# A second expert matrix kept beside the ring, the combination summed in PSUM over all lots, and the last right half in one piece

## What was changed

A second down matrix, of the last expert of the last lot but two, is loaded beside the ring, into `u`, at the same place in the order as the first. For that `u` must be free: the scaled copy of the tokens is no longer made, the tokens are moved from `h` itself, and `sel` holds the tokens' scale in place of ones. It is built from the sum and the product of the two positions of a token (`AWAY` becomes -2048 from -65536). `h` now stays as it is through all lots: the combinations of all lots accumulate in four PSUM banks, and VectorE adds them to `h` once, after the last lot. To free those banks, the down outputs use banks 0 and 1, and the experts of the first and last lot take turns in banks 2 and 3. The last lot's right half is loaded, multiplied, copied and combined in one piece.

```diff
...
-SPARE = (LOTS - 2) * FIRST + FIRST - 1
+SPARE = ((LOTS - 3) * FIRST + FIRST - 1, (LOTS - 2) * FIRST + FIRST - 1)
...
+        both = sb("both", [P, TT])
+        product = sb("product", [P, TT])
...
         def view(tile, a, shape):
...
-        resident = (spare[:, :], view(uT, D, [D]))
+        resident = {LOTS - 3: (u[:, 0, :], u[:, 1, :]), LOTS - 2: (spare[:, :], view(uT, D, [D]))}
...
-                A.plan(("expert", l, i), RING_ORDER[i % ARENA], 1 if i == SPARE else 2 if i < ITEMS - 2 else LOT)
+                A.plan(("expert", l, i), RING_ORDER[i % ARENA], 1 if i in SPARE else 2 if i < ITEMS - 2 else LOT)
...
         def sums(tt, a):
...
-            return bank[3 * tt] if a > HALF else bank[6 + tt]
+            return bank[4 + 2 * tt + a // HALF][:, a % HALF:]
...
         def split_lots(q, g):
...
-                    nc.scalar.activation(part[e], bank[4 + e][:, :], ACT.Copy).then_inc(sem("part_ready"), 1)
+                    nc.scalar.activation(part[e], bank[2 + e % 2][:, :], ACT.Copy).then_inc(sem("part_ready"), 1)
...
-            nc.scalar.activation(ys[:, 0, :], bank[4][:, :], ACT.Copy).then_inc(q.y0_ready, 1)
-            if by_column(q, g):
-                A.spent(act, q.key(g, LOT + 1))
-                nc.scalar.activation(ys[:, 1, FE:], bank[2][:, 0:FE], ACT.Copy).then_inc(q.y0_ready, 1)
+            nc.scalar.activation(ys[:, 0, :], bank[0][:, :], ACT.Copy).then_inc(q.y0_ready, 1)
...
         def route(dve, V, l, step):
...
         def pick(dve, V, q, n):
...
+            V.tensor_tensor(both[:, :], cur[:, :, 0], cur[:, :, 1], ALU.add)
+            V.scalar_tensor_tensor(out=product[:, :], in0=cur[:, :, 0], scalar=-1.0, in1=cur[:, :, 1],
+                                   op0=ALU.mult, op1=ALU.mult).then_inc(q.sel_step, 1)
+            dve.wait_ge(q.sel_step, n * 4 + 1)
             for tt in range(TT):
-                V.tensor_scalar(sel[:, tt, :], c("iota"), cur[:, tt, 0:1], None, ALU.is_equal).then_inc(q.sel_step, 1)
-                dve.wait_ge(q.sel_step, n * 3 + tt + 1)
-                V.scalar_tensor_tensor(out=sel[:, tt, :], in0=c("iota"), scalar=cur[:, tt, 1:2],
-                                       in1=sel[:, tt, :], op0=ALU.is_equal, op1=ALU.add).then_inc(q.sel_built, 1)
+                V.scalar_tensor_tensor(out=sel[:, tt, :], in0=c("iota"), scalar=both[:, tt:tt + 1], in1=c("iota"),
+                                       op0=ALU.subtract, op1=ALU.mult).then_inc(q.sel_step, 1)
+                dve.wait_ge(q.sel_step, n * 4 + tt + 2)
+                V.tensor_scalar(sel[:, tt, :], sel[:, tt, :], product[:, tt:tt + 1], st[:, 4 + tt:5 + tt],
+                                ALU.is_equal, ALU.mult).then_inc(q.sel_built, 1)
...
-        def dve_lots(dve, V, q, it0, some, ending=False):
+        def dve_lots(dve, V, q, it0, some):
...
-                if by_column(q, g):
-                    A.spent(dve, q.key(g, LOT))
-                    V.tensor_copy(ys[:, 1, 0:FE], bank[5][:, 0:FE]).then_inc(q.y1_ready, 1)
-                    cuts = ((0, HALF), (HALF, HALF + FE), (HALF + FE, D))
-                else:
-                    q.down_done(dve, g, it)
-                    V.tensor_copy(ys[:, 1, :], bank[5][:, :]).then_inc(q.y1_ready, 1)
-                    cuts = ((0, HALF), (HALF, D))
-                for i, (a, b) in enumerate(cuts):
-                    for tt in range(TT):
-                        dve.wait_ge(q.combined, it * 4 + 2 * q.pieces + (2 * i + tt + 1))
-                        dst = h[:, tt, a:b]
-                        V.tensor_tensor(dst, dst, sums(tt, a)[:, 0:b - a], ALU.add)\
-                         .then_inc(q.added, 1)
-                    if ending and g == LOTS - 1 and i == 0:
-                        dve.wait_ge(q.added, it * 4 + 2 * q.pieces + 2)
-                        V.memset(flags[:, 0:1], 0.0).then_inc(sem("left_added"), 1)
+                q.down_done(dve, g, it)
+                V.tensor_copy(ys[:, 1, :], bank[1][:, :]).then_inc(q.y1_ready, 1)
+
+        def summed(dve, V, l, early):
+
+            q, last = main[l], (LOTS * (l + 1) - 1) * 4
+            for hf in range(2):
+                for tt in range(TT):
+                    if early:
+                        dve.wait_ge(q.combined, last + 2 * hf + tt + 1)
+                    dst = h[:, tt, hf * HALF:(hf + 1) * HALF]
+                    V.tensor_tensor(dst, dst, sums(tt, hf * HALF)[:, 0:HALF], ALU.add).then_inc(q.added, 1)
+                if hf == 0 and early and l == DEPTH - 1:
+                    dve.wait_ge(q.added, 4 * l + 2)
+                    V.memset(flags[:, 0:1], 0.0).then_inc(sem("left_added"), 1)
+
...
         def keep_warm(n, o):
...
-                    ins = mm_(bank[2 + k // 4][:, (k % 4) * P:(k % 4 + 1) * P], u[:, tt, k * P:(k + 1) * P],
+                    ins = mm_(bank[2 + k // 4][:, (k % 4) * P:(k % 4 + 1) * P],
+                              h[:, tt, :].rearrange("p (d k) -> p k d", k=KD)[:, k, :],
...
-                if g and e >= 2:
-                    pe.wait_ge(q.added, (it - 1) * 4 + 2 * q.pieces + (e + 1))
+                if e >= 2:
+                    pe.wait_ge(sem("part_ready"), split_lots(q, g) * LOT + e - 1)
...
-                    ins = mm_(bank[4 + e][cg:cg + SLOTS, :].rearrange("p (w f) -> p w f", w=2),
+                    ins = mm_(bank[2 + e % 2][cg:cg + SLOTS, :].rearrange("p (w f) -> p w f", w=2),
...
-        def pe_combine(pe, q, g, it, a, b, banks_used):
+        def pe_combine(pe, q, g, it, a, b):
...
-                if banks_used:
-                    pe.wait_ge(q.added, it * 4 + 2 * q.pieces + (tt + 1))
-                mm_(sums(tt, a)[:, 0:b - a], wT[:, g % 2, tt * P:(tt + 1) * P], flat[:, a:b], True, True)\
-                    .then_inc(q.combined, 1)
+                mm_(sums(tt, a)[:, 0:b - a], wT[:, g % 2, tt * P:(tt + 1) * P], flat[:, a:b],
+                    q in main and g == 0, True, skip_group_check=True).then_inc(q.combined, 1)
...
         def pe_columns(pe, q, g, it):
...
-            right = q.weights(g, LOT + 1).rearrange("p (a e j n) -> p a e j n", a=2, e=LOT, j=2)
+            right = q.weights(g, LOT + 1).rearrange("p (e j n) -> p e j n", e=LOT, j=2)
...
             def down(o, w):
...
-            q.landed(pe, g, LOT, it)
-            down(bank[4], left).then_inc(q.y_done, 1)
-            pe.wait_ge(sem("third_quarter_landed"), 16 * LOT * (q.l + 1))
-            q.used(down(bank[5][:, 0:FE], right[:, 0]), g, LOT)
-            pe.wait_ge(q.w_ready, it + 1)
-            pe.wait_ge(q.y0_ready, it + q.pieces + 1)
-            pe_combine(pe, q, g, it, 0, HALF, False)
-            q.landed(pe, g, LOT + 1, it)
-            q.used(down(bank[2][:, 0:FE], right[:, 1]), g, LOT + 1)
-            pe.wait_ge(q.y1_ready, it + 1)
-            pe_combine(pe, q, g, it, HALF, HALF + FE, True)
-            pe.wait_ge(q.y0_ready, it + q.pieces + 2)
-            pe_combine(pe, q, g, it, HALF + FE, D, False)
+            for hf, w in enumerate((left, right)):
+                q.landed(pe, g, LOT + hf, it)
+                ins = down(bank[hf], w)
+                if hf:
+                    q.used(ins, g, LOT + 1)
+                else:
+                    ins.then_inc(q.y_done, 1)
+                    pe.wait_ge(q.w_ready, it + 1)
+                pe.wait_ge((q.y0_ready, q.y1_ready)[hf], it + 1)
+                pe_combine(pe, q, g, it, hf * HALF, (hf + 1) * HALF)
+            slot = q.key(g, LOT)
+            A.done(nc.tensor.matmul(bank[3][:, 0:T], ident, con[:, 0:T], start=True, stop=True), slot)
...
         def pe_lots(pe, q, it0, some):
...
-                if q in main and g == LOTS - 2:
-                    pe.wait_ge(sem("resident_landed"), 32 * (q.l + 1))
-                    downs[LOT - 1] = resident
+                if q in main and g in resident:
+                    pe.wait_ge(sem("resident_landed"), 64 * (q.l + 1))
+                    downs[LOT - 1] = resident[g]
                 for hf in range(2):
+                    if hf and g + 1 < LOTS:
+                        pe.wait_ge(q.w_ready, it + 2)
...
-                            ins = mm_(bank[4 + hf][ce:ce + SLOTS, :], hT[:, j, ce:ce + SLOTS],
+                            ins = mm_(bank[hf][ce:ce + SLOTS, :], hT[:, j, ce:ce + SLOTS],
...
-                    pe.wait_ge((q.y0_ready, q.y1_ready)[hf], it + (0 if hf else q.pieces) + 1)
-                    pe_combine(pe, q, g, it, hf * HALF, (hf + 1) * HALF, hf == 1)
+                    pe.wait_ge((q.y0_ready, q.y1_ready)[hf], it + 0 + 1)
+                    pe_combine(pe, q, g, it, hf * HALF, (hf + 1) * HALF)
...
-                if j == LOT:
-                    half = slot.rearrange("p (e j n) -> p e j n", e=LOT, j=2)
-                    for e in range(LOT):
-                        sp.dma_start(half[:, e], four[e, :, :, 0:HALF]).then_inc(landed, 16)
-                else:
-                    half = slot.rearrange("p (a e j n) -> p a e j n", a=2, e=LOT, j=2)
-                    for e in range(LOT):
```

(45 more changed lines are left out.)

## The computation

```python
h = x
for layer in range(2):
    u = rms_norm(h, norm_mix[layer])
    h = h + mixer(u, ...)                       # even or odd
    u = rms_norm(h, norm_ffn[layer])
    h = h + hier_moe(u, ...)
return rms_norm(h, norm_final)

def hier_moe(u, w_group, b_group, w_router, b_router, w_gate, w_up, w_down):
    # 256 tokens; 4 groups of 8 experts: the best group, then the top 2 of its experts, with gates
    glog = (uf @ w_group).astype(f32) + b_group
    gprob = softmax(glog); g_sel = argmax(glog); g_gate = gprob[g_sel]
    elog = (uf @ w_router + b_router)[group g_sel]
    top_p, top_i = top_k(softmax(elog), 2); top_p = top_p / sum(top_p)
    combine = one_hot(g_sel * 8 + top_i, 32) * (g_gate * top_p)
    def chunk(xc, cc):                          # w_gate, w_up: 32 x 1024 x 256; w_down: 32 x 256 x 1024
        h = silu(einsum('nd,edf->nef', xc, w_gate)) * einsum('nd,edf->nef', xc, w_up)
        h = h * cc[..., None]
        return einsum('nef,efd->nd', h, w_down)
```

## Baseline

| | |
|---|---|
| median time | 690.7 us |
| profiled execution, its span | 689.81 us, 688.0 us |
| TensorE matmul busy | 600.8 us, 87% |
| VectorE busy | 246.9 us, 36% |
| ScalarE busy | 122.4 us, 18% |
| DMA | 240.79 MB, mean 350 GB/s |
| adds into h from the combination (L725) | 68, together 44.6 us busy |
| chain that ended last | TensorE 56%, DMA 20%, issuing queue 16% |

### One profiled run, no edit

The page is one execution under the profiler, slowest core; times in us unless marked ns, Lnnn a source line. Parts: engine busy times, 40 slices in busy tenths (PEclk is TensorE's granted clock), DMA queues, the critical chain, the costliest instruction groups (busy, mean ns, idle before and its releaser), DMA issues.

```text
span 688.0 us, 9015 instructions
## 1 busy us (share of the span) xinstructions
PE 600.8 (87%) x3654; PEld 341.1 (50%) x3654; DVE 246.9 (36%) x738; ACT 122.4 (18%) x296; POOL 16.3 (2%) x18
## 2 busy tenths in 40 slices
PE   8999899999984959598999999999999894866894
PEld 6888546544441414142875874447533451423522
DVE  2545724544323224032210615526244440404023
ACT  3044615110000000002202423314200000000014
POOL 1320000000000000000100000000000000000001
PEclk9999999999998879799999999999999997979799
DMA  8996967599999999999994123669799999999995
GB/s 329 426 386 215 413 260 284 200 422 422 420 421 421 421 422 420 417 418 380 413 410 185 60 117 123 244 274 397 309 422 420 422 420 421 422 421 420 418 403 184
DMA packets 39427, 240.79 MB, mean 350 GB/s; under 512 B 4208, under 2 KB 8928, under 8 KB 14416
## 3 DMA queue, kind: packets, MB, share of 16 engines
q1 hardware_dynamic: 36912, 232.78, 83.1%
q0 software_dynamic: 1792, 6.62, 2.7%
q10 hardware_dynamic: 672, 0.70, 0.3%
HBM read 239.01 MB, written 4.51 MB: 354 GB/s over the span
## 4 chain that ended last, share of the span: by engine, by line
PE 56%; DMA 20%; SPq 16%; DVE 5%; issue 1%; ACT 1%; DVEq 0%; ACTq 0%
PE bank L1516 32%; PE bank L738 22%; DMA ring<-in_up 16%; SPq L907 9%; SPq L892 3%; DMA ring<-in_down 3%; SPq L896 2%; SPq L915 2%; PE bank L1527 1%; DMA h<-in_x 1%; PE bank L1702 1%; DVE h L725 0%; PE bank L1704 0%; PE bank L1703 0%; DVE scratch L569 0%
## 5 line engine op out<-in xcount | busy, mean ns | idle before, releaser
L738 PE MATMUL bank<-ring,uT 128*32 128x512 f32 x1024 | 132.0, 657 | 54.5 <-DMA ring<-in_up 54.5
L738 PEld LDWEIGHTS bank<-ring,uT 128*32 128x32 f32 x1024 | 38.2, 119 | 140.6 <-issue 138.7
L1516 PE MATMUL bank<-uT,ring 128*128 128x256 f32 x400 | 89.6, 381 | 0.4 <-DVE uT L1285 0.4
L1516 PEld LDWEIGHTS bank<-uT,ring 128*128 128x128 f32 x400 | 75.0, 190 | 11.9 <-issue 1.3
L705 DVE TENSOR_TENSOR silhs<-silhs,bank 128x256 f32<-128x256 f32 x16 | 6.7, 421 | 182.2 <-ACT silhs L536 182.2
L738 PE MATMUL bank<-ring,hT 128*32 128x512 f32 (+1 forms) x528 | 59.1, 570 | 9.2 <-DVE hT L707 8.3
L738 PEld LDWEIGHTS bank<-sel,u 128*128 128x128 f32 x512 | 58.4, 192 | 13.6 <-issue 13.6
L738 PE MATMUL bank<-scratch,wT 128*128 128x512 f32 (+1 forms) x136 | 63.1, 589 | 0.2
L738 PE MATMUL bank<-sel,u 128*128 128x128 f32 x512 | 61.4, 278 | 1.1 <-DVE sel L667 1.1
L1516 PE MATMUL bank<-ring,u 128*128 128x512 f32 x128 | 57.8, 600 | 0.0
L725 DVE TENSOR_TENSOR h<-h,bank 128x512 f32<-128x512 f32 (+1 forms) x68 | 44.6, 656 | 16.3 <-PE bank L738 14.6
(11 more groups left out here) (179 smaller groups left out, 539.9 us busy)
## 6 DMA issues: line engine op xcount, KB each, us to landing
ring<-in_gate SPq DMA_DIRECT2D x64, 1024.0 KB, 23.4
ring<-in_up SPq DMA_DIRECT2D x64, 1024.0 KB, 26.0
ring<-in_down SPq DMA_DIRECT2D x54, 1024.0 KB, 19.0
ring<-in_stream SPq DMA_DIRECT2D x12, 2048.0 KB, 21.5
ring<-in_down SPq DMA_DIRECT2D x8, 512.0 KB, 18.6
ring<-in_down SPq DMA_DIRECT2D x16, 256.0 KB, 7.5
bias_rows<-short_rows POOLq DMA_DIRECT2D x2, 1536.0 KB, 27.2
ring<-bias_rows POOLq DMA_DIRECT2D x2, 1024.0 KB, 15.4
```

The costliest lines, as they stand in the source:

```text
L738: return nc.tensor.matmul(o, lhsT, rhs, start=start, stop=stop, **kw)
L1516: return carry(nc.tensor.matmul(o, lhsT, rhs, start=start, stop=stop, **kw))
```

## Forecast, written ahead of the run

The prediction took the weight stream (421 GB/s) as the bound where the change acts; its terms, -5.0 - 0.8 + 0.6 + 0.8 = -4.4 us, gave 686.3 us, range 684.2 to 688.9 us.

## Timing with the edit

The kernel now needs 4.2% more time.

The changed kernel takes 721.43 us (median of three, 717.27 to 721.87) against 690.7 us: 1.0417 times the time before, 95% interval 1.0345 to 1.0488. It is slower by 31 us, where 4 us less had been forecast. The profiled execution took 721.87 us, with a span of 720.1 us.

What follows compares the result with a forecast made beforehand.

Steps and rivals of the forecast that it cites:

- strided reads of h look free: Token moves: TensorE's strided reads of h cost nothing, as the transposes that do them now take 0.13 us each.
- The strongest case against the forecast: TensorE's tail and later restart cost 2 us more each per layer (later landing, slower strided loads): 694 us; no separate chance.
- The second matrix, -5.0 us,: Weight stream: a second matrix beside the ring fills 2.5 us of the pause in both layers, -5.0 us in all.
- The last right half, +0.3 us a layer.: Layer end: the undivided half starts once all landed, about 676.5 us; 5.0 us follow, against 4.8 now: +0.3 us a layer.
- The faster rate forecast for its rows of 2 KB: Last right half's load: 2 KB rows lift the stretch from 353 GB/s towards 380 to 420, about -0.4 us a layer.
- The later start, +0.4 us a layer,: Before the first token moves: two small operations and one wait more in the selection restart the stream +0.4 us later per layer.
- the removed adds and the scaling would bring nothing: Adds into h and scaling of tokens leave VectorE and ScalarE, without gain, as the stream waits for neither.

## Afterwards

### Why the prediction was wrong

**The main cause.** The change moves the tokens straight from h, and so TensorE loads every eighth column, 32 bytes apart. Each such load takes 334 ns where neighbouring columns take 192, and the move of one lot 7.89 us where it took 3.84. With side-by-side loads and all else of the change kept (the features then reach the experts in another order, so this run is of use for its time alone), the kernel takes 690.34 us and not 721.43; with strided loads put into the kernel before, and nothing else, it takes 715.8 us instead of 690.34. The Trainium skill, "SBUF — State Buffer", section "Specifications (TRN2)", says that a cacheline holds 16 bytes, that full bandwidth needs at least two hits in a line, and that each step to a new line pays a penalty. These runs agree in that reads 32 bytes apart are slower, and give the price here: 1.74 times the duration of a load (334 / 192), and, as loads overlap one another, 2.05 times that of a whole move (7.89 / 3.84).

**The step that failed: "strided reads of h look free".** The forecast of 686.3 us had no term for them; they cost about 31 us. The step was taken from the pace of the layer's first transposes, 1.59 us for 12 of them, 0.13 us each. That pace is of other instructions (a transpose is one matmul in the trace, a token move's float32 product two), and it wasn't set against transposes without a stride. The trace before had the comparison: the loads of the transposes that read h side by side (106.5 us) take 140 to 142 ns, those that read it with the stride (327.2 us) 188 to 208:

```profile
L1527 PEld LDWEIGHTS bank<-con,h x8: 140/141/142, 106.5 to 107.6; 128*128 128x128 f32 x8
...
L1527 PEld LDWEIGHTS bank<-con,h x16: 188/193/208, 327.2 to 328.9; 128*128 128x128 f32 x16
```

Even this would have priced the token moves too low, at 1.37 times a load (193 / 141) and not 1.74. The strongest case against the forecast had named slower loads, but at 694 us it priced them far too low.

**How 4.05 us a move became 31 us.** Sixteen moves cost TensorE 65 us more (16 x 4.05). In the middle lots much of that hides, because a lot's twelve matrices of 1.05 MB need 30 us of stream at 421 GB/s, and TensorE 23.7 us. Three things don't hide. In layer 0, against the run with side-by-side loads:

- The ring is still full at the start, so every delay of TensorE delays the refill. The first reload is issued at 134.61 us instead of 130.29 (129.76 before the change); the stream has 11 GB/s in 125 to 135 us, and 238 GB/s in 155 to 160 us where side-by-side loads leave it 421. Lot 6's weights land at 287.94 instead of 280.63 us: +7.3 us.
- TensorE now reaches the branch in front of lot 6 at 287.3 us, when its weights are about to land; before the change it was there 7.8 us ahead of them. A stall behind the branch that used to be covered is now open. From the landing to the end of lot 6's gate and up matmuls it takes 19.0 us instead of 13.1: +6.0 us. Of these, 4.5 us are the idle gaps (4.44 and 1.92 against 0.24 and 1.61), and 1.5 us the 64 matmuls themselves (12.75 against 11.30), as TensorE's granted clock stays at 0.50 until about 304 us and not 289. With lots 6 and 7 ahead of the branch the whole kernel takes 715.01 us, 6.4 us less than with them behind it; lot 6's matmuls then follow the landing at a granted clock of 1.00 and take 7.07 us.
- From there on TensorE works nearly without a break to the end of the layer, and lot 7's own move adds its 4.05 us.

The sum is 7.3 + 6.0 + 4.05 = 17.3 us, and the next layer starts 345.59 - 328.25 = 17.3 us later. In layer 1 the same comparison, to the end of the last add into h, gives 13.6 us (712.26 - 681.32 - 17.3). How long the stall is differs between kernels and even between layers, and with it the price: strided loads in the kernel before cost 25.5 us and not 31. The Trainium skill, "Runtime: NRT & Kernel Launch", section "Instruction fetch mechanics", says that a taken branch to a place outside what is already fetched has to wait for a fetch. The stall's place agrees, as it moved when the branch was moved; no run here shows the fetch itself.

**The second matrix, -5.0 us,** from filling 2.5 us of the stream's pause in each layer. The mechanism was right, and the size perhaps too large: it is worth 3.5 us by the medians (693.81 us with one, 690.34 with two, both with side-by-side loads), within a spread that doesn't exclude 5. The traces show where it is lost. In layer 0 lot 6's weights did come 3.4 us earlier, but TensorE, arriving nearer to them, met the stall behind the branch and ran longer at the low clock, and the next layer started no earlier (328.25 against 328.15 us); in layer 1 the last add ends 2.5 us earlier (681.32 against 683.87).

**The last right half, +0.3 us a layer.** This was counted from the landing of the last quarter, as if the stream still set the end. With side-by-side loads it doesn't in layer 0, where the right half starts without a wait for its weights, and by only 0.21 us in layer 1:

```profile
322.66 1.92 PE L740 MATMUL bank<-ring,hT 128*32 128x512 f32 x16
...
675.87 1.92 PE L740 MATMUL bank<-ring,hT 128*32 128x512 f32 x16 [0.21 <-DMA ring<-in_down]
```

In layer 1 the last add ends 5.5 us after the landing (675.82 to 681.32), where 5.0 were counted. What was left out is the overlap: the quarters let TensorE multiply the third quarter while the left half is copied, and combine the left half while the third quarter is copied. In one piece TensorE waits 0.81 us for each copy, and a copy and the last adds are of 512 columns. From the start of the left half to the first step behind the last add into h it takes 10.2 and 10.4 us in the two layers of the run with side-by-side loads, and took 9.1 and 8.6 us before: +1.1 and +1.8 us. This is read from the traces; no run has the quarters put back alone. The faster rate forecast for its rows of 2 KB is there (367 and 353 GB/s in 668 to 671 and 671 to 674 us became 385 and 373 in that run), but no run separates what it is worth.

**The later start, +0.4 us a layer,** is there but doesn't reach the end of layer 0: the first move starts at 124.52 instead of 123.99 us with side-by-side loads, and yet with one matrix the last lot's left half starts at 317.89 us, where it started at 318.11 before. That the removed adds and the scaling would bring nothing held: 32.6 us less of busy VectorE, and no gain.

**A term that the forecast lacked: the final norm, +1.1 us.** With one matrix and side-by-side loads the trace is 3.7 us longer than before: 0.9 us in layer 0, 1.7 us in layer 1, and 1.1 us behind the last add into h. There VectorE's sum of squares over 512 columns takes 1.59 us, as in every run with the undivided right half; before, and with strided loads alone in the kernel before, it takes 0.69:

```profile
681.39 0.69 DVE L1494 CUSTOM_DVE_ANT_0 u<-h 128x512 f32<-128x512 f32 x1
...
681.47 1.59 DVE u L1487
```

(The first line is of the timeline before, the second of the chain with side-by-side loads.) GpSimd's two products on h were over at 681.35 us before; with side-by-side loads they start 1.2 us later and are still under way, to 682.52. That the two slow each other fits all six traces, but no run here tests it. The second matrix gives back what these three pieces cost.

### What to carry to other kernels

Before an operand is read from another tensor, look at the distance between its elements along the free axis, and find a load in the trace with that distance beside one without it; compare the load rows, not the pace of a chain. Price a slower operation by what it delays and not only by its busy time: where a full ring waits for its first slots, and where a branch or a serial tail has little lead left, its microseconds come through. And cutting a last transfer in pieces can pay in overlapped copies even when the landing isn't what the end waits for, which is read from the traces here and not tested alone.

### What the runs showed of the hardware that was not expected

A float32 load of 128 columns into TensorE takes 192 ns with neighbouring columns and 334 ns with 32 bytes between them, and its matmul of 128 columns then shows 405 ns in place of 278, though the matmul's own moving operand is unchanged. A move issues one matmul every 0.12 us with neighbouring columns and one every 0.25 us with the stride (32 in 3.84 and in 7.89 us), and the load path is busy without a gap in it: at this size the loads set the pace.

A branch on TensorE was followed by 3.0 to 4.4 us without work in the five places where TensorE came to it with little lead, and in three of them by a second gap: 4.44 and 1.92 us in front of lot 6, and 4.22 and 3.06 us around the next layer's first transposes when the lots stood ahead of the branch. Before the change nothing of it could be seen, as TensorE reached the branch 7.8 us ahead of the weights.

An early arrival has a price of its own. After the 7.8 us of idle time before the change, lot 6's 64 gate and up matmuls began at a granted clock of 0.50 and took 9.80 us; where TensorE had been idle for only 1.44 us, with the strided loads and the lots ahead of the branch, the clock stayed at 1.00 and they took 7.07 us.
